# The softmax heads' values are divided on ScalarE in eight operations with a scale by partition, instead of on VectorE in two

## What was changed

The two multiplications of VectorE by the broadcast reciprocal are removed, with their semaphore `v_pvn`. ScalarE gets a function `values_divide` of eight activations (one by group and slot, 128 x 64 each, with the reciprocal as the scale of each partition), placed between the exponentials of the first chunk of step s and the layer norm's activation; the last tile's stands after the eight relus of the first MLP unit. The semaphore `a_o` takes the place of `v_pvn`, and VectorE's reciprocal waits for it, since `rden` is read by ScalarE. The diff without the lists of semaphore names:

```diff
--- before.py
+++ after.py
...
@@ -420,7 +420,7 @@
                 pe.wait_ge(v_mask, s + 1)
                 pe.wait_ge(a_v, s + 1)
                 if s >= 1:
-                    pe.wait_ge(v_pvn, s)
+                    pe.wait_ge(a_o, s)
                 if s == 0:
                     pe.wait_ge(a_Sb, 2)
                     pe.wait_ge(g_qtm, 2)
...
@@ -692,6 +692,20 @@
                     act.wait_ge(p_o, s)
                     act.copy(Sb[:, :, :], S[:, :, :]).then_inc(a_Sb, 1)
 
+            def values_divide(s):
+
+                n = 1 if s == 0 else 4
+                act.wait_ge(v_rden, s + 1)
+                if s == 1:
+                    act.wait_ge(d_os, 16)
+                elif s >= 2:
+                    act.wait_ge(d_ms[(s - 1) % 2], n_ms(s - 1))
+                for g in range(2):
+                    for f in range(n):
+                        ins = act.activation(o_sb[:, f * 128 + g * 64:f * 128 + g * 64 + 64], PB[B_PV[g]][:, f * 65:f * 65 + 64],
+                                             AF.Copy, scale=rden[:, g, f:f + 1])
+                ins.then_inc(a_o, 1)
+
             def ln_normalise(s):
                 t = tile_of(s)
                 R = rows_of(t)
...
@@ -742,6 +756,8 @@
                     sq_copy(s + 1)
                     skv_copies(s + 1)
                 exps(s, 0)
+                if s >= 1:
+                    values_divide(s - 1)
                 if s >= 2:
                     ln_normalise(s - 2)
                 if s >= 1:
...
@@ -757,6 +773,7 @@
                     x1_cast(X1_ORDER[s - 3])
             for fc in range(8):
                 relu(0, fc)
+            values_divide(NS - 1)
             ln_normalise(NS - 2)
             ln_normalise(NS - 1)
             for t in BLK[1]:
...
@@ -869,16 +886,9 @@
                                  sexp[p][:, :].rearrange("p (c g f) -> p g f c", c=2, g=2)[:, g], op=ALU.add)
                 ins.then_inc(v_den, 1)
                 dve.wait_ge(v_den, s + 1)
+                if s >= 1:
+                    dve.wait_ge(a_o, s)
                 dve.reciprocal(rden[:, :, 0:n], den[:, :, 0:n]).then_inc(v_rden, 1)
-                dve.wait_ge(v_rden, s + 1)
-                if s == 1:
-                    dve.wait_ge(d_os, 16)
-                elif s >= 2:
-                    dve.wait_ge(d_ms[1 - p], n_ms(s - 1))
-                for g in range(2):
-                    ins = TT(o_sb[:, 0:128 * n].rearrange("p (f g d) -> p f g d", g=2, d=64)[:, :, g, :], slots(g)[:, :, 0:64],
-                             rden[:, g, 0:n].unsqueeze(2).broadcast_to([128, n, 64]), op=ALU.mult)
-                ins.then_inc(v_pvn, 1)
 
             def ret_mask(s):
                 R = rows_of(tile_of(s))
...
@@ -1399,7 +1409,7 @@
 
             def o_transposes(s):
                 i = s % 2
-                sp.wait_ge(v_pvn, s + 1)
+                sp.wait_ge(a_o, s + 1)
                 if s == 0:
                     sp.dma_start_transpose(out=osT.unsqueeze(1), in_=o_sb[:, 0:128]).then_inc(d_os, 16)
                     return
```

More of the change, by code:

```diff
@@ L316, in build_nc @@
             "p_proj", "p_sc", "p_o", "p_kv", "p_ss", "p_pv", "p_op", "p_up", "p_dn"))
-        (a_gcol, a_wo, a_sq, a_V, a_kvf, a_v, a_th, a_Sb, a_ex, a_sexp, a_lnn, a_x1bf, a_hr, a_n2) = (sem(n) for n in (
-            "a_gcol", "a_wo", "a_sq", "a_V", "a_kvf", "a_v", "a_th", "a_Sb", "a_ex", "a_sexp", "a_lnn", "a_x1bf",
+        (a_gcol, a_wo, a_sq, a_V, a_kvf, a_v, a_th, a_Sb, a_ex, a_sexp, a_lnn, a_o, a_x1bf, a_hr, a_n2) = (sem(n) for n in (
+            "a_gcol", "a_wo", "a_sq", "a_V", "a_kvf", "a_v", "a_th", "a_Sb", "a_ex", "a_sexp", "a_lnn", "a_o", "a_x1bf",
             "a_hr", "a_n2"))
-        (v_rq, v_rk, v_sr, v_sq, v_sk, v_skf, v_mx, v_nm, v_den, v_rden, v_pvn, v_mask, v_S, v_gst, v_gmv, v_gate, v_gn, v_oadd,
+        (v_rq, v_rk, v_sr, v_sq, v_sk, v_skf, v_mx, v_nm, v_den, v_rden, v_mask, v_S, v_gst, v_gmv, v_gate, v_gn, v_oadd,
          v_lst, v_lmv, v_lst2, v_st2, v_w2, v_yadd, v_y) = (sem(n) for n in (
-             "v_rq", "v_rk", "v_sr", "v_sq", "v_sk", "v_skf", "v_mx", "v_nm", "v_den", "v_rden", "v_pvn", "v_mask", "v_S", "v_gst",
+             "v_rq", "v_rk", "v_sr", "v_sq", "v_sk", "v_skf", "v_mx", "v_nm", "v_den", "v_rden", "v_mask", "v_S", "v_gst",
              "v_gmv", "v_gate", "v_gn", "v_oadd", "v_lst", "v_lmv", "v_lst2", "v_st2", "v_w2", "v_yadd", "v_y"))
```

## The program it belongs to

```python
def sink_softmax(s, sinks):
    snk = jnp.broadcast_to(sinks.astype(jnp.float32).reshape(SWA_KV_HEADS, SWA_REP, 1, 1), s.shape[:-1] + (1,))
    p = jax.nn.softmax(jnp.concatenate([s, snk], axis=-1), axis=-1)
    return p[..., :-1]
...
    p = sink_softmax(s, sinks)
    o = jnp.einsum('bcgrqk,bckgd->bcqgrd', p.astype(v.dtype), vb)
    return o.reshape(b, L, SWA_W)
```

## Where the time went without the edit

| | before |
|---|---|
| time, median of 3 (lowest to highest) | 943.17 us (941.95 to 943.86) |
| profiled execution: time, span of the slowest core | 943.53 us, 942.0 us |
| TensorE, matmuls busy | 752.8 us (80%) |
| VectorE busy | 431.1 us (46%) |
| ScalarE busy | 256.3 us (27%) |
| GpSimd busy | 434.6 us (46%) |
| spans of the eight cores | 933.9 to 942.0 us |

### Its profile

How to read it: one execution, slowest core, us unless ns; L and a number is a source line. 1 busy time by engine, 2 the same in 40 slices (tenths; PEclk the granted TensorE clock), 3 DMA queues, 4 the chain that set the end, 5 groups by cost and what they waited for, 6 DMA issues and landing times.

```text
span 942.0 us, 14222 instructions; the slowest of 8 cores (933.9 to 942.0 us)
## 1 busy us (share of the span) xinstructions
PE 752.8 (80%) x4248; PEld 366.1 (39%) x4248; DVE 431.1 (46%) x949; ACT 256.3 (27%) x578; POOL 434.6 (46%) x518
## 2 busy tenths in 40 slices
PE   1362987788887887378489999999999999988990
PEld 0120443334434433133144455554555545544430
DVE  0121788868888888323001122221222212377786
ACT  0024335434343434121143211112111121133312
POOL 6031366755667568365142325223252232255555
PEclk9996999999999999688689999999999999999995
DMA  9999656768666757813923005600065000011113
GB/s 140 173 202 182 124 105 112 126 114 138 132 119 116 141 107 124 152 29 71 180 47 90 1 1 70 109 1 1 1 90 90 1 1 1 1 67 61 57 45 134
DMA packets 139306, 81.44 MB, mean 86 GB/s; under 512 B 111840, under 2 KB 123072, under 8 KB 139232
## 3 DMA queue, kind: packets, MB, share of 16 engines
q1 hardware_dynamic: 121072, 53.59, 27.7%
q0 software_dynamic: 18160, 26.94, 19.6%
HBM read 71.50 MB, written 9.47 MB: 86 GB/s over the span
## 4 chain that ended last, share of the span: by engine, by line
PE 59%; DMA 13%; issue 9%; DVE 8%; POOL 5%; SPq 4%; ACT 2%; DVEq 0%; POOLq 0%; ACTq 0%
PE pb L552 21%; PE pb L570 21%; PE pb L372 12%; DMA WA<-w_in 5%; DMA x1T<-x1bf 3%; DMA PT<-P 3%; PE pb L525 1%; DMA xT<-xb 1%; SPq L1381 1%; DVE on L933 1%; POOL qk_tm L1081 1%; DVE yacc L944 1%; DVE lst L982 1%; DVE rB L821 1%; DVE rA L819 1%
## 5 line engine op out<-in xcount | busy, mean ns | idle before, releaser
L1281 POOL TENSOR_TENSOR hT<-hr 128x384 bf16<-128x384 bf16 (+2 forms) x160 | 156.6, 983 | 283.4 <-ACT hr L724 273.7
L372 PE MATMUL pb<-WA,xT 128*128 128x512 bf16 (+3 forms) x816 | 188.5, 380 | 82.2 <-DMA xT<-xb 38.0
L552 PE MATMUL pb<-x1T,WA 128*128 128x384 bf16 (+2 forms) x1120 | 218.4, 346 | 27.1 <-ACT hr L724 13.5
L724 ACT ACTIVATE hr<-pb 128x384 bf16<-128x384 f32 (+2 forms) x160 | 82.1, 517 | 352.3 <-PE pb L552 336.4
L973 DVE TENSOR_TENSOR yacc<-yacc,pb 128x512 f32<-128x512 f32 (+1 forms) x102 | 69.4, 686 | 199.1 <-PE pb L570 199.0
L552 PEld LDWEIGHTS pb<-x1T,WA 128*128 128x128 bf16 x1120 | 110.5, 99 | 123.0 <-issue 38.9
L372 PEld LDWEIGHTS pb<-WA,xT 128*128 128x128 bf16 (+1 forms) x816 | 78.5, 103 | 168.4 <-issue 106.6
L570 PE MATMUL pb<-WB,hT 128*128 128x512 bf16 (+1 forms) x544 | 119.4, 379 | 3.5 <-DVE yacc L973 3.5
L570 PE MATMUL pb<-WA,hT 128*128 128x512 bf16 (+1 forms) x544 | 119.3, 379 | 0.0
L570 PEld LDWEIGHTS pb<-WB,hT 128*128 128x128 bf16 (+1 forms) x544 | 52.9, 98 | 67.9 <-issue 5.3
L570 PEld LDWEIGHTS pb<-WA,hT 128*128 128x128 bf16 (+1 forms) x544 | 53.1, 98 | 63.9 <-issue 0.8
(11 more groups left out here) (123 smaller groups left out, 747.0 us busy)
## 6 DMA issues: line engine op xcount, KB each, us to landing
yacc<-xp SPq DMA_DIRECT2D x16, 512.0 KB, 5.0
y_p<-yacc SPq DMA_DIRECT2D x16, 512.0 KB, 2.6
WA<-w_up POOLq DMA_DIRECT2D x14, 512.0 KB, 8.9
WA<-w_in POOLq DMA_DIRECT2D x5, 1024.0 KB, 34.5
xb<-xp POOLq DMA_DIRECT2D x16, 256.0 KB, 5.1
WA<-w_down POOLq DMA_DIRECT2D x8, 512.0 KB, 14.2
WB<-w_down POOLq DMA_DIRECT2D x8, 512.0 KB, 16.5
yacc<-w_out SPq DMA_DIRECT2D x1, 2048.0 KB, 15.5
```

Of the source, the lines that this page charges most:

```text
L372: ins = pe.matmul(PB[BANK[name]][0:R, 0:c1 - c0], lhsT=xT[s % 2][:, kc, 0:R], rhs=w_in_sb(name)[:, kc, :], start=(kc == 0), stop=(kc == 7))
L552: ins = pe.matmul(PB[up_bank(fc)][:, 0:ncol], lhsT=wup(bi, kc)[:, fc * 128:(fc + 1) * 128], rhs=x1T[b][:, kc, :], start=(kc == 0), stop=(k ...
L724: act.activation(hr[n % 2][:, 0:ncol], PB[up_bank(fc)][:, 0:ncol], AF.Relu).then_inc(a_hr, 1)
L1281: TT(hT[u % 2][:, fc, 0:ncol], hr[n % 2][:, 0:ncol], hr[n % 2][:, 0:ncol], op=ALU.mult).then_inc(g_hT, 1)
```

## On the chip

The kernel now needs 3.2% more time.

The changed kernel takes 974.1 us (median), the kernel before 943.33 us: ratio 1.0318, 95% interval 1.0289 to 1.0347. It is slower by 30 us; 928 us was forecast. Times are medians of all executions, ratios leave out those in the chip's slower state: one of the changed kernel's four took 1045.56 us, and the other three have a median of 973.07 us.

The account below looks back on a forecast made before the run. The prediction took VectorE to bound the token-mixer loop, the other engines standing behind it. A gain of 1.1 us in each of 14 steps, 15 us, with the MLP untouched, gave 928 us, range 917 to 942.

Parts of the forecast that it names:

- The operation that was to run sooner: VectorE's second `nm` in the token-mixer loop, 2.36 us: ready near 255.5, ahead of GpSimd's multiplication near 255.7, key products from 255.7, not 258.57.
- The estimate of ScalarE's time: ScalarE in the token-mixer loop: eight 64-column operations, 1.7 us, ahead of the layer-norm activation, ending near 255.7 instead of 254.0.
- I count 1.1 us in each of 14 steps: Token-mixer loop: GpSimd's key additions up to 1.8 us sooner, TensorE, busy 85%, taking back some; 15 us in all.
- what the others stand behind: VectorE in the token-mixer loop, 18.6 us a step: works without a gap from the first rotary products to the key products.
- the case on the other side, 955 us: SyncE's queue: divided values 1.6 us later, transposes behind them hold back the next values; 0.8 us net a step; slower 0.13.
- the next attention values: What SyncE's transposes, queued behind divided values coming at 254.5 instead of 252.9 us, would hold back in the slower case.

## Looking back

### Why the prediction was wrong

**The main cause.** The divided values come about 1.7 us later in a step, 8.17 instead of 6.49 us after the step's projections begin, and SyncE, which issues its transposes in order at about 1.2 us each, stands still until they are there. The x tile, the transposed input that the next step's projections read, stands behind six transposes, the first two of them those of the values. In the step that was read it used to land 1.2 us before TensorE needed it; now TensorE waits for it, 34.9 us over 13 steps instead of 2.4, while its waits for VectorE's residual, which used to start the step, fell from 18.5 to 7.4 us. With that delay put into the unchanged kernel alone, by one more wait on SyncE, the time was 972.9 us (ratio 1.0296), against 974.1 us (1.0318) with the change. With the x tile's transpose put ahead of the divided values, the changed kernel took 951.9 us; the same order took the kernel before from 943.8 to 939.8 us, so about 18 of the 30 us hang on the x tile. The delay of the whole queue makes the full loss; which transfer carries the other 12 us is only read from the trace (last paragraph of this part).

**The operation that was to run sooner does so in part of the steps, and no gain in time shows.** The forecast rested on a four-column operation of VectorE (the negated row maximum) that took 2.36 us because GpSimd's multiplication by the layer-norm weight began with it. In the step at 245.82 us of the changed kernel it ran in 0.16 us, 0.2 us ahead of that multiplication; over the kernel these operations fell from 36.1 to 20.3 us, and in six of 14 steps it slipped ahead. The unchanged kernel with the delay alone, which has none of this saving, took as long as the changed one (972.9 against 974.1 us). With the x tile's transpose put ahead, every other step of the changed kernel from 119 us on took 16.7 to 17.2 us instead of 18.6, but the steps between took 22 to 26 us. The Trainium skill's page "SBUF — State Buffer", section "SBUF: two separate sides", says that a VectorE operation with two SBUF inputs and a GpSimd operation that reads SBUF share a pair of ports, which the one that starts first holds for its whole instruction. The trace agrees: 2.36 us against 0.16 us for the same shape, ending when GpSimd's 2.34 us end.

**The estimate of ScalarE's time was right.** Eight activations were put at 1.7 us and took 1.77 us; the values were expected 1.6 us later.

**The step that failed** is the one that let the saving on VectorE carry into the step as a whole ("I count 1.1 us in each of 14 steps"). It took VectorE for what the others stand behind; the rows that it names for that chain show the key products alone, and over 119 to 365 us 38.9% of the chain lay on TensorE's projections. It priced the saved time along the chain that set the end before, and did not look for what stood just behind that chain: a transpose with 1.2 us of slack, put off by 1.7 us. The delay of the values was known to the prediction and used only for the case on the other side, 955 us. It named the next attention values as what would be held back; their waits (for the transposed exponentials) came to 5.5 us, those of the next projections to 34.9 us. Each step grew by 2.1 us instead of shrinking by 1.1.

**TensorE's clock fell with it.** Of 28 us added to the loop, 12.5 us are TensorE waiting and 15.7 us are the projections running longer, with the granted clock at 0.93 instead of 0.99. The length of one wait doesn't tell which step runs slower: in the changed kernel sixteen matmuls took 4.2 us after an idle time of 4.4 us and 4.4 us after 2.1 us; in the unchanged kernel they took 2.76 us after 2.36 us, and with the delay alone 2.76 us after 3.5 us. Nor is a lower clock a loss of the same size by itself. In the unchanged kernel with the x tile's transpose put ahead, two cores had a granted clock of 0.91 in 115 to 370 us and TensorE busy 224 us there, against 204 to 208 us on the other six, and their spans were 932.7 and 937.0 us against 930.1 to 936.3. So the split says where the time lies; what the clock alone cost was not tried.

**What stays open.** With the x tile's transpose put ahead, the changed kernel (951.9 us) is 8 us behind the kernel before and 12 us behind the kernel before in the same order (939.8 us). There TensorE waits 26.9 us in six waits for the transposed exponentials, which stand later in the same queue. That this is the rest of the same cause is read from the trace and was not tried. The lateness of the values alone doesn't explain it: the kernel before in that order issued their transposes up to 8.3 us after the projections' start in steps of 18.6 us, as late as in the changed kernel's short steps (8.2 us), and took no longer.

### What to carry to other kernels

When work moves to another engine, ask when its result is there, and then what else stands behind that result in an in-order queue: the price may be paid by a transfer that has nothing to do with it. For every such transfer compare the slack (landing against first use) with the delay before counting a saving on the busy engine, and remember that the saving itself makes the first use come sooner: with two activations in place of eight (all four slots of a group divided by the first slot's sum) the values came 0.8 us later and VectorE's residual 0.6 us sooner, and TensorE waited for the x tile 11 times although the slack had been 1.2 us. Look at the granted clock too: here the first matmuls of nine steps in 14 fell to the lower level after the change.

### What the runs showed that was not expected

A DMA transpose holds SyncE for about 1.2 us while it is issued (medians of 1.18 to 1.25 us by tile in the kernel before), and ten of them make up 12 us of a step of 18.6 us; those of the values, queries, keys and exponentials landed 2.3 to 2.8 us after their issue began. The Trainium skill's page "DMA: Bandwidth & Descriptors", section "Issuing engines are not separate DMA queues", says that the time on the sequencer is usually small next to the DMA itself; here it is about half of it for these. In the changed kernel the order of issue was worth 22 us.

Putting the x tile's transpose first also made the kernel before a little faster, 939.8 us (ratio 0.9958, interval 0.9944 to 0.9972), although its trace shows TensorE waiting for the x tile for only 2.4 us in thirteen steps.
